# The end of a hybrid attention block: tile 6's root and scaling placed around the last additions, and roots refined in three operations

**Profile.** One profiled execution on the slowest core, in us unless ns is written; L12 is line 12 of the kernel. 1 busy time (PEld: TensorE's weight loads), 2 busy tenths in 40 slices (PEclk: granted clock), 3 DMA queues, 4 the chain that ended last, 5 costly groups with the idle time before them and its releaser, 6 DMA issues.

```text
span 718.3 us, 10802 instructions
## 1 busy us (share of the span) xinstructions
PE 687.1 (96%) x3830; PEld 573.9 (80%) x3830; DVE 483.9 (67%) x993; ACT 424.7 (59%) x884; POOL 360.4 (50%) x322
## 2 busy tenths in 40 slices
PE   2899999999999999999999999999999999999995
PEld 0667878788888888888888888888888888888884
DVE  4977997955575758555757585557675956546666
ACT  5875759665576657655756576557566755314222
POOL 1020365477984454789746446867486651311100
PEclk9999999999999999999999999999999999999998
DMA  9942132233441310334403102454032564973222
GB/s 352 409 182 89 42 135 88 63 103 118 147 140 38 118 60 1 103 118 150 150 26 118 59 1 89 160 179 175 17 123 74 193 223 179 324 232 112 66 118 117
DMA packets 35463, 93.14 MB, mean 130 GB/s; under 512 B 4297, under 2 KB 5961, under 8 KB 34898
## 3 DMA queue, kind: packets, MB, share of 16 engines
q1 hardware_dynamic: 30994, 81.05, 32.0%
q0 software_dynamic: 2832, 7.34, 3.3%
q10 hardware_dynamic: 1584, 4.05, 1.4%
HBM read 68.81 MB, written 23.63 MB: 129 GB/s over the span
## 4 chain that ended last, share of the span: by engine, by line
PE 73%; DVE 13%; POOL 5%; ACT 4%; issue 4%; DMA 0%; DVEq 0%; ACTq 0%; POOLq 0%
PE psum L1614 12%; PE psum L1713 12%; PE psum L1615 11%; PE psum L1622 11%; PE psum L1701 8%; PE psum L1677 6%; PE psum L1646 4%; PE psum L1645 4%; DVE work L1267 3%; DVE stacks L1235 1%; POOL work L734 1%; DVE work L1175 1%; POOL w_lo L683 1%; POOL w_lo L685 1%; PE psum L1649 1%
## 5 line engine op out<-in xcount | busy, mean ns | idle before, releaser
L1614 PE MATMUL psum<-h_hi,w_hi 128*128 128x512 f32 x448 | 184.2, 411 | 0.8 <-DVE stacks L1235 0.5
L1615 PE MATMUL psum<-h_lo,w_hi 128*128 128x512 f32 x448 | 175.7, 392 | 0.0
L734 POOL TENSOR_TENSOR work<-work 128x127 f32<-128x127 f32 (+3 forms) x64 | 83.3, 1302 | 137.8 <-DVE work L1267 137.8
L973 ACT ACTIVATE pt_hi<-psum 128x512 fp32r<-128x512 f32 (+1 forms) x192 | 87.4, 491 | 72.0 <-PE psum L1677 69.3
L1328 DVE TENSOR_TENSOR pt_lo<-psum,pt_hi 128x512 fp32r<-128x512 f32 (+1 forms) x192 | 100.7, 552 | 42.6 <-ACT pt_hi L973 41.1
L1622 PE MATMUL psum<-h_hi,w_lo 128*128 128x512 f32 x448 | 120.6, 391 | 0.0
L1267 DVE TENSOR_TENSOR_SCAN work<-work 128x128 f32<-128x128 f32 (+3 forms) x64 | 99.2, 1550 | 27.6 <-ACT work L934 27.2
L1622 PEld LDWEIGHTS psum<-h_hi,w_lo 128*128 128x128 f32 x448 | 84.1, 188 | 19.3
L1614 PEld LDWEIGHTS psum<-h_hi,w_hi 128*128 128x128 f32 x448 | 84.0, 187 | 15.8 <-issue 1.2
L1615 PEld LDWEIGHTS psum<-h_lo,w_hi 128*128 128x128 f32 x448 | 84.2, 188 | 14.6
L740 POOL TENSOR_SCALAR work<-work,small 128x128 f32<-128x128 f32 (+3 forms) x64 | 47.9, 750 | 93.1 <-DVE small L1290 93.1
(11 more groups left out here) (186 smaller groups left out, 1324.8 us busy)
## 6 DMA issues: line engine op xcount, KB each, us to landing
w_raw<-in_w_blocks SPq DMA_DIRECT2D x30, 512.0 KB, 4.0
w_split_scratch<-work SPq DMA_DIRECT2D x16, 512.0 KB, 3.0
work<-in_x SPq DMA_DIRECT2D x12, 512.0 KB, 7.8
work<-in_w_ada_t SPq DMA_DIRECT2D x10, 512.0 KB, 7.1
y_split_scratch<-work SPq DMA_DIRECT2D x10, 512.0 KB, 3.5
v_stack_early<-in_w_ada_t SPq DMA_DIRECT2D x8, 512.0 KB, 3.5
work<-forget_scratch SPq DMA_DIRECT2D x8, 512.0 KB, 5.8
work<-in_w_out SPq DMA_DIRECT2D x16, 256.0 KB, 3.3
```

The lines of the kernel that those rows point to most:

```text
L734: nc.gpsimd.tensor_tensor(U[g % 2][:, 0:n - 1], U[g % 2][:, 0:n - 1], R[g % 2][:, 1:n], ALU.mult).then_inc(s_prob, 1)
L973: nc.scalar.activation(pt_hi[:, a:e, (g % 2) * P:(g % 2 + 1) * P], bank, ACT.Copy).then_inc(s_thi, 1)
L1614: nc.tensor.matmul(bank, hi, h_hi[:, c_, cols], start=(c_ == 0), stop=False)
L1615: nc.tensor.matmul(bank, hi, h_lo[:, c_, cols], start=False, stop=False)
```

**Old kernel.**

| | us |
|---|---|
| median of 3 runs | 720.65 |
| lowest and highest | 720.45, 722.5 |
| the profiled execution | 720.08, its span 718.3 |
| PE busy | 687.1 (96%) |
| DVE busy | 483.9 (67%) |
| ACT busy | 424.7 (59%) |

**Reference program.**

```python
def rmsnorm(x, g):
    x32 = x.astype(jnp.float32)
    r = lax.rsqrt(jnp.mean(x32 * x32, axis=-1, keepdims=True) + EPS)
    return (x32 * r).astype(x.dtype) * g

h = rmsnorm(x, g_norm) * (1.0 + scale) + shift        # x: (1, 1024, 1024), float32
z = h @ w_in                                          # q, k, v of both kinds, gate path, forget logits
o_sb = stick_breaking_attention(q_sb, k_sb, v_sb)     # 8 heads of 64
o_fx = forgetting_attention(q_fx, k_fx, v_fx, log_f)  # 8 heads of 64
y = concatenate([rmsnorm(o_sb, g_grp[:512]), rmsnorm(o_fx, g_grp[512:])]) * silu(g_path)
x = x + (1.0 + gate) * (y @ w_out)
return rmsnorm(x, g_final)
```

**Change tried.** The Newton step y(1.5 - 0.5 v y^2) behind the reciprocal takes three operations in place of four, for every root of the kernel. For tile 6 (the last but one) the root and the scaling of the first half of its columns stand between tile 7's two half additions, and the scaling of the second half behind them, ahead of tile 7's mean. The thresholds of the semaphores are set to match; tile 6 is still stored as a whole, when both halves are scaled.

```diff
-                nc.vector.tensor_tensor(t, t, v, ALU.mult).then_inc(s_rn, 1)
+                nc.vector.scalar_tensor_tensor(out=t, in0=t, scalar=-0.5, in1=v, op0=ALU.mult,
+                                               op1=ALU.mult).then_inc(s_rn, 1)
                 dve.wait_ge(s_rn, steps + 3)
-                nc.vector.tensor_scalar(t, t, -0.5, 1.5, ALU.mult, ALU.add).then_inc(s_rn, 1)
+                nc.vector.scalar_tensor_tensor(out=y, in0=t, scalar=1.5, in1=y, op0=ALU.add,
+                                               op1=ALU.mult).then_inc(s_rn, 1)
                 dve.wait_ge(s_rn, steps + 4)
-                nc.vector.tensor_tensor(y, y, t, ALU.mult).then_inc(s_rn, 1)
-                dve.wait_ge(s_rn, steps + 5)
-                refined[0] += 5
+                refined[0] += 4
...
             def store(t):
-                act.wait_ge(s_done, t + 1)
+                act.wait_ge(s_done, t + 1 if t < TB - 2 else TB)
                 act.dma_start(out_tiles[t], RES[t]).then_inc(s_store[t], 16)
...
-            for t in range(TB + 1):
+            for t in range(TB - 1):
                 if t >= 1:
                     mean_of_tile(t - 1)
-                if t < TB:
-                    add_parts(t)
+                add_parts(t)
                 if t >= 1:
-                    final_norm(t - 1)
+                    final_root(t - 1)
+                    final_scale(t - 1, slice(0, D))
+
+            mean_of_tile(TB - 2)
+            add_last(0, s_oph, 1, s_finh)
+            final_root(TB - 2)
+            final_scale(TB - 2, first)
+            add_last(1, s_op, TB, s_fin)
+            final_scale(TB - 2, second)
+            mean_of_tile(TB - 1)
+            final_root(TB - 1)
+            final_scale(TB - 1, first)
+            final_scale(TB - 1, second)
```

More of the change, by code:

```diff
@@ L649, in _ @@
             load_z(2)
-            sp.wait_ge(s_done, TB)
+            sp.wait_ge(s_done, TB + 1)
             sp.dma_start(out_tiles[TB - 1][:, 0:HALF], RES[TB - 1][:, 0:HALF]).then_inc(s_store[TB - 1], 16)
@@ L827, in scale_rows @@
                 cols = X_PARTS[part]
-                act.wait_ge(s_rn, 5)
+                act.wait_ge(s_rn, 4)
                 for t in range(2):
@@ L833, in spread_diagonal @@
             def spread_diagonal():
-                act.wait_ge(s_rn, 10)
+                act.wait_ge(s_rn, 8)
                 for t in range(4, TB):
@@ L1114, in _ @@
                     store(t - 1)
-            act.wait_ge(s_done, TB + 1)
+            act.wait_ge(s_done, TB + 2)
             act.dma_start(out_tiles[TB - 1][:, HALF:], RES[TB - 1][:, HALF:]).then_inc(s_store[TB - 1], 16)
@@ L1467, in add_parts @@
                 tile = RES[t].rearrange("p (a n) -> p a n", a=2)
[L1468 to L1474, removed]
                 nc.vector.scalar_tensor_tensor(out=tile, in0=psum[:, 2 * (t % 4):2 * (t % 4) + 2, :],
@@ L1477, in add_parts, with add_last @@
                                                op1=ALU.add).then_inc(s_fin, 1)
+            def add_last(half, in_psum, number, done):
+                t = TB - 1
+                cols = slice(half * HALF, (half + 1) * HALF)
+                dve.wait_ge(in_psum, number)
+                if half == 0 and sb_tiles.index(t) < STORED:
+                    dve.wait_ge(s_zld[sb_tiles.index(t)], 16)
+                nc.vector.scalar_tensor_tensor(out=RES[t][:, cols], in0=psum[:, 2 * (t % 4) + half, :],
+                                               scalar=rms_y[:, TB + t:TB + t + 1], in1=RES[t][:, cols],
+                                               op0=ALU.mult, op1=ALU.add).then_inc(done, 1)
             def mean_of_tile(t):
@@ L1486, in mean_of_tile, with final_root @@
                 mean_square(row_max[:, t % 2:t % 2 + 1], ss_x[:, t:t + 1], D)
-            def final_norm(t):
+            def final_root(t):
                 slot = t % 2
@@ L1491, in final_norm, with final_scale @@
                              neg_max[:, slot:slot + 1], 5 + t)
[L1492 to L1495, removed]
+            def final_scale(t, cols):
+                slot = t % 2
+                nc.vector.scalar_tensor_tensor(out=RES[t][:, cols], in0=RES[t][:, cols],
+                                               scalar=row_inv[:, slot:slot + 1], in1=CUM[1][:, cols],
+                                               op0=ALU.mult, op1=ALU.mult).then_inc(s_done, 1)
+            first, second = slice(0, HALF), slice(HALF, D)
             dve.wait_ge(s_row, 16)
-            for t in range(TB + 1):
+            for t in range(TB - 1):
                 if t >= 1:
                     mean_of_tile(t - 1)
-                if t < TB:
-                    add_parts(t)
+                add_parts(t)
                 if t >= 1:
-                    final_norm(t - 1)
+                    final_root(t - 1)
[10 more added lines that the diff above has]
+            final_scale(TB - 1, second)
         @block.tensor
```

**Forecast.** TensorE was taken to set the time up to about 710 us, then a serial VectorE and ScalarE tail. Tail 1.4 us and start 0.2 us off 720.65 us gave 719.0 us, range 718.3 to 719.9.

**Outcome.** About level: a run takes 0.35% less time than it did.

| | before | after |
|---|---|---|
| median of 7 runs each, us | 720.45 | 718.49 |
| lowest and highest, us | 719.92, 722.5 | 717.7, 718.73 |
| the profiled execution, us (span) | 720.08 (718.3) | 718.5 (716.7) |
| PE, DVE, ACT busy, us | 687.1, 483.9, 424.7 | 685.0, 483.0, 424.5 |

The ratio is 0.9965 (0.9955 to 0.9976): 0.35% faster. The difference of the medians is 1.96 us, or 0.27%. The two differ because of two executions of the kernel before, at 722.14 and 722.5 us, which no execution of the changed kernel in this measurement matched and which a median hardly sees: the means are 720.89 and 718.39 us, 2.50 us or 0.35% apart.

The account below looks back on a forecast made before the run.

Parts of the forecast that it names:

- ScalarE's last root: In the tail, ScalarE's root for tile 7 starts at 711.79 instead of 713.07 us: 1.28 us gained.
- The half scaling: Tile 6's first half scaling, about 0.7 us, ends at about 710.05 us, just as TensorE's last half is there.
- Tile 7's root: At the end of the tail, this root is one operation shorter and gives 0.19 us more.
- the stores: Final stores move as a whole; the gap between tile 6's and tile 7's shrinks a little, 0.05 us taken off.
- The whole tail: Serial VectorE and ScalarE work behind TensorE's last matmul: the change gives about 1.4 us there.
- The start: Two roots on the chain at the kernel's start lose 0.2 us each; half of these 0.4 us counted.
- the sum of 1.65 us: Total gain over the whole kernel: 720.65 - 1.4 - 0.2 = 719.0 us, a gain of 0.23%.
- the verdict: Whole kernel's time: within 0.3% 0.70, faster by over 0.3% (under 718.49 us) 0.27, slower by over 0.3% 0.03.
- the slower side: Tile 6's half scaling overruns and TensorE waits for a load, or a 722.5 us run: about 722.9 us; chance 0.03.

Follow-up runs that it names:

- the two later measurements: The whole change, unaltered, run twice more against the kernel before: medians 718.76 us (ratio 0.9966) and 718.02 us (ratio 0.9973).

**Why the prediction was wrong: the mechanism was right, the size too small.**

The main cause of the gain is the tail. In the kernel before, VectorE did tile 6's whole root and scaling between tile 7's last addition and tile 7's mean, and ScalarE stood idle for 1.51 us with the sum of squares done. The change puts root and half the scaling ahead of the last addition, and the idle time is 0.22 us. From TensorE's last matmul to the last scaling it took 4.65 us before and 3.18 us in all three profiles of the changed kernel: 1.47 us. With the new order alone it took 3.63, with the short roots alone 4.27. The two together give 0.07 us more than the sum of 1.02 and 0.38, since the shorter roots of tiles 5 and 6 also let tile 6's work fit the gap: without them the last addition starts 0.27 us late.

Point by point:

- ScalarE's last root was to come 1.28 us earlier. Measured from the last addition it came 1.29 us earlier. Right.
- The half scaling was to end at 710.05 us, just as the last addition could start. It ended at 709.95, and the addition started at 709.97, as long after the last matmul (0.43 us) as before. Right, and right for the reason given: with the longer roots it is late.
- Tile 7's root was to give 0.19 us more. It gave 0.18. An operation of a root takes 0.15 to 0.16 us on one column and 0.17 on eight, whether it does one or two steps of arithmetic, so the number of operations counts. By the Trainium skill (VectorE: DVE Perf Modes, the section on the TRN2 errata) an operation on SBUF pays a fixed extra latency, and the formula there for an fp32 add, (N + 151)/0.96 ns, which the page measured at 512 and 2048 columns, gives an estimate of 158 ns for one column and 166 for eight; the trace agrees.
- 0.05 us were taken off for the stores. None was lost: the last scaling to the end of the span took 4.03 us before and 3.98 after. The whole tail was sized at 1.4 and measured 1.47 up to the last scaling.
- The start was counted with 0.2 us, half of its 0.4. TensorE is about 0.4 us ahead at 45.6 us in three of the five traces with short roots at the start and 0.21 and 0.28 us behind in the other two; at 51 us it is 0.09 us ahead to 1.03 us behind, and in most traces that place follows a load. In each set of runs the executions of a kernel fall in two groups, about 2 us apart. By the medians of the lower group, short roots at the start alone gave 0.43 us, and the whole change without them only 0.10 us less than with them (0.17 and 0.25 among the executions at the highest granted clocks). So 0.2 is inside what was measured, and not confirmed.

What failed is the sum of 1.65 us, and with it the verdict that the time stays within 0.3% in 7 cases of 10. The measured gain is 1.96 us by the medians, 1.94 us between the lower groups in each of three measurements, and 2.50 us by the means of the first. Two things were put at nothing.

The first is a root between the start and the tail. The change shortens every root, and the sum counted only two at the start and those of the last tiles. The root of the group norm at 602 us also stands ahead of a wait of TensorE: from the wait before it to the wait behind it TensorE took 5.23 us with the old roots and 5.04 in all three profiles of the changed kernel, 0.19 us less. Tail, this root and the start make 1.47 + 0.19 + 0.10 to 0.43 = 1.76 to 2.09 us, which takes in the 1.94. The whole change without the short roots at the start gained 1.84 us in the lower group, where tail and this root make 1.66; among the executions with a granted clock of 0.996 or more it gained 1.61 (720.04 against 718.43 us). For the new order alone the tail makes 1.02 us, and the runs have 1.14 and, at these clocks, 0.74, so the runs place a part of the gain only within some 0.3 us.

The second weighs more in the ratio: executions of the kernel before some 2 us longer than its others. The 722.5 us among the times of before was read as a chance of the slower side only, for the changed kernel. In the first measurement 2 of 7 executions of before and none of the change were of that kind. Without these two, the mean of before is 720.32 us, 1.93 above that of the change; the two add 0.57 us, which makes the 2.50 us or 0.35% of the ratio (0.9965, 0.9955 to 0.9976) where the medians have 0.27%. That none of the change was among them was at least in part luck: in the two later measurements it was 4 of 12 and 1 of 11. In two traces of such executions, of kernels with parts of the change, TensorE ran at half clock for a while around 600 us. No trace of a long execution of the kernel before was kept; in the later measurements its granted clock was 0.991 to 0.993 in them, against 0.993 to 0.997 in the others. The order of the end, which acts after 680 us, can't have brought about what happens at 600.

**What to carry to other kernels.**

In a tail of alternating engines, look for the engine that idles with its input ready, and ask what else the engine ahead of it does first: work for an earlier tile belongs in the gap before the last input arrives, cut so that it fits (here 0.77 us of root and 0.75 of scaling in a gap that then left 0.02 us). Where the gap would be overrun, shorter work ahead of it counts too: the short roots were worth 0.38 us in the tail with the old order and 0.45 with the new. When a helper gets shorter, go through every place that calls it and look for who waits behind it: here a third place, in the middle of the kernel, gave 0.19 us. For a gain of a quarter of a per cent, compare the executions group by group where they fall in groups, and keep a range for the share of each.

**What the runs showed of the hardware.**

The clock fell in a stretch in which TensorE had not idled. Windows of three executions: columns are the stretch, its length, the busy time and number of instructions of PE, PEld, DVE, ACT and POOL, then the granted clock, the DMA share and GB/s. First the kernel before, then the kernel with the short roots alone, then the changed kernel:

```profile
590.00:596.00 6.00, 6.00 (x48) 5.65 (x47) 2.35 (x12) 2.76 (x4) 0.80 (x1) 1.00 1.01 379
596.00:603.00 7.00, 7.00 (x33) 5.86 (x32) 3.41 (x15) 5.81 (x11) 0.92 (x1) 0.76 0.67 262
```

```profile
590.00:596.00 6.00, 6.00 (x46) 5.61 (x45) 2.35 (x10) 2.54 (x4) 0.80 (x1) 0.95 0.99 369
596.00:603.00 7.00, 7.00 (x25) 5.88 (x26) 3.47 (x14) 5.54 (x9) 0.91 (x1) 0.56 0.72 280
```

```profile
590.00:596.00 6.00, 6.00 (x48) 5.56 (x46) 2.35 (x11) 2.29 (x4) 0.80 (x1) 1.00 0.99 362
596.00:603.00 7.00, 5.90 (x35) 4.88 (x36) 3.60 (x14) 6.61 (x11) 0.91 (x1) 1.00 0.75 291
```

TensorE was busy for 6.00 of 6 us in all three, and then the clock went from full (2.4 GHz) to half (1.2 GHz) for a part of the next 7 us in the first, for most of them in the second (0.50 from 596 to 600 us), and not at all in the third. The kernel with the new order alone, whose instructions up to 680 us are those of the kernel before, was as busy there and kept the full clock, so it differs from execution to execution. The third spends 1.1 us of them waiting, for this row of its waits:

```profile
PE psum L1697 <- DVE small L1319: 1.1, 1, 1.1
```

So the half clock costs less than it takes away. The kernel before, with the shorter stretch and no wait left there, has its last matmul at 709.62 us, and the same instructions with the full clock and the wait of 1.1 us have it at 709.18 us: the shorter stretch cost some 0.4 us. With the longer stretch it came at 711.38 us, some 2 us later. That is the distance of the upper group, and of its three traces two have this longer stretch. The third, of the whole change with the old roots at the start, has a stretch as short as the first at 600 us (0.76 from 596 to 603 us) and another early one (0.93 and 0.90 from 40 to 60 us), and TensorE was 1.65 us late already at 47.6 us; why, is open. So the upper group is not one thing.

The Trainium skill (TensorE: Matmul & The Clock Gate, Part 1) has the same two levels, 1.2 and 2.4 GHz, and puts the lower one behind idle time; here it came behind a busy stretch, so in this case the measurement decides, and the cause of the fall stays open.
